# Hybrid diffusion step: the RWKV recurrence of all heads as one stage of 20 steps

## The edit

The four heads become one stage with one stream per engine and 20 steps, written out. There is no loop over heads, no barrier between them, and step c prepares step c+1 across a head's end too. What stood ahead of and behind each head's steps is cut into pieces, and `beside(h, n, gap)` on PE, ACT and DVE says which piece stands in which of the nine gaps of step n of head h. Pieces of PE that need PSUM use banks 0 and 7 in turn (24 uses for each head); a use waits until ACT or DVE has read the use before it in that bank. Only the first head's pieces still stand ahead of all steps, and the last head's group norm behind them.

Further edits: Sigmoid is computed as Tanh of half the argument with 0.5x + 0.5 behind it on DVE; the reciprocal goes in four parts; the sum with the identity moves from GpSimd to DVE (`mask_first`) and the diagonal blocks go straight from PSUM by ACT (`last_x`). The context step leaves out the products with its zero state. Increments go to bank 5, levels to bank 2, corners to bank 6; `output` waits until the state is taken, and all of it now stands ahead of the first `lower`. The first `update` stands ahead of `pair_a`. State, parameters, up weights and y have two buffers.

The core of the diff (the pieces on the three engines, and the order of a step on PE; lines that only dispatch are drawn together, conditions on the first and the last step dropped):

```diff
-        def head_pair(h, more):
-            with stage(nc, "up_loaded", "rkv_ready", ...) as st, nc.Block() as block:
...
-        with nc.Fori(0, H - 1) as h:
-            head_pair(h, True)
-        head_pair(H - 1, False)
+                        sp.wait_ge(side_ready[1], before(h - 1, V + 1) + 1)
                         sp.dma_start(w[:], g.ins["w_rw"][l, h + 1]).then_inc(g.w_rw_loaded, 16)
...
+                def side(h, i):
+                    if before(h, i):
+                        pe.wait_ge(side_taken[i % 2], before(h, i))
+                    return g.ps[:, 7 * (i % 2), :]
+                def project(h, i, q):
...
+                    for k in (2 * q, 2 * q + 1):
+                        m = mm(bank, w[:, k, which, :], g.hT[:, k, half(p)], start=k == 0, stop=k == KB - 1)
...
+                def beside(h, n, gap):            # PE
+                    if n == 0:
+                        if gap == 2: values(h)
+                        if 3 <= gap < 7 and more: project(h, K, gap - 3)
+                        if gap >= 7 and more: project(h, K + 1, gap - 7)
+                    if n == 1:
+                        if gap < 2 and more: project(h, K + 1, gap + 2)
+                        if gap == 3 and h: turn_back(h - 1)
+                        if gap >= 5 and more: project(h, R, gap - 5)
+                    if n == 2:
+                        if gap < 4 and more: project(h, R + 1, gap)
+                        if gap == 4: bonus_sums(h)
+                        if gap == 6 and more: norm_sums(h)
+                        if gap == 8 and more: ups(h, UPA)
+                    if n == 3:
+                        if gap == 1 and more: ups(h, UPA + 2)
+                        if gap == 2: up_gate(h)
+                        if gap in (3, 4) and more: ups(h, UPW + 2 * (gap - 3))
+                        if gap >= 5 and more: project(h, V, gap - 5)
+                    if n == 4 and gap < 4 and more: project(h, V + 1, gap)
...
+                    start_inverse(c); solve(c - 1);    beside(h, n, 0)
+                    third_power(c);   increment(c - 1); beside(h, n, 1)
+                    eighth_power(c);  output(c - 1);    beside(h, n, 2)
+                    lower(c, 0);      beside(h, n, 3)
+                    update(c, 0);     pair_a(c + 1, 0); lower(c, 1); pair_a(c + 1, 1); beside(h, n, 4)
+                    update(c, 1);     token_major(c + 1); lower(c, 2); pair_b(c + 1, 0 and 1); beside(h, n, 5)
+                    update(c, 2);     right_side(c);    beside(h, n, 6)
+                    halfway(c);       corners(c + 1, 0); beside(h, n, 7)
+                    edges(c);         corners(c + 1, 1); beside(h, n, 8)
...
+                def beside(h, n, gap):            # ACT: copies of the projections not shown
+                    if n == 0 and gap == 8 and h: group_root(h - 1)      # Sqrt
+                    if n == 2 and gap == 6 and more: roots(h)            # Sqrt, ahead of edges(c)
+                    if n == 3 and gap == 0 and more: sigmoids(h, UPA)    # Tanh, ahead of thirds(c)
+                    if n == 3 and gap == 1 and more: sigmoids(h, UPA + 2)
+                    if n == 3 and gap in (3, 4) and more: sigmoids(h, UPW + 2 * (gap - 3))
...
+                def beside(h, n, gap):            # DVE: gap 1, 2, 3 stand ahead of the masks of the three levels
+                    if n == 0: gap 2: centre(h - 1, 0);  gap 3: centre(h - 1, 1)
+                    if n == 1: gap 1: centre(h - 1, 2);  gap 2: finish(h - 1);  gap 3: parameters(h + 1), mix_k(h + 1)
+                               gap 4: bonus_products(h), square_k(h + 1)
+                    if n == 2: gap 3: bonus_values(h);   gap 4: inverse_norm(h + 1, 0)
+                    if n == 3: gap 1: inverse_norm 1, 2; gap 2: inverse_norm 3, keys 0
+                               gap 3: rates, keys 1, 2;  gap 4: decays, keys 3, 4, 5
+                    if n == 4: gap 1: mix(h + 1, 0);     gap 3: mix_v(h + 1)
```

More of the change, by code:

```diff
@@ L1293, in _ @@
[L1293 to L1316, removed]
@@ new lines, in _ @@
+                ups(-1, UPA)
+                ups(-1, UPA + 2)
+                norm_sums(-1)
+                ups(-1, UPW)
+                ups(-1, UPW + 2)
+                for p in range(2):
+                    for q in range(4):
+                        project(-1, V + p, q)
+                for d in range(2):
+                    pair_a(0, d)
+                token_major(0)
+                corners(0, 0)
+                for d in range(2):
+                    pair_b(0, d)
+                corners(0, 1)
@@ new lines, in _ @@
+                parameters(0)
+                mix(0, 1)
+                square_k(0)
+                mix(0, 0)
+                rates(0)
+                for part in range(4):
+                    inverse_norm(0, part)
+                for part in range(3):
+                    keys(0, part)
+                decays(0)
+                sums(0)
+                for part in range(3, 6):
+                    keys(0, part)
+                factors(0)
+                mask_near(0)
+                mask_upper(0)
@@ new lines, in _ @@
+                mask_first(0)
+                mask_b(0)
+                mix_v(0)
+                dve.wait_ge(st.zeroed, 3)
+                for c in range(M):
+                    h, n, ahead = c // NC, c % NC, c + 1 < M
+                    if ahead:
+                        sums(c + 1)
+                    fourth(c)
+                    if c:
+                        take_state(c - 1)
+                        scale_state(c)
+                    beside(h, n, 1)
+                    mask_level(c, 0)
+                    if c:
+                        take_output(c - 1)
+                    if ahead:
+                        factors(c + 1)
+                    beside(h, n, 2)
+                    mask_level(c, 1)
+                    if ahead:
+                        mask_near(c + 1)
+                        mask_upper(c + 1)
+                        mask_first(c + 1)
+                    beside(h, n, 3)
+                    mask_level(c, 2)
+                    if ahead:
+                        mask_b(c + 1)
+                    beside(h, n, 4)
@@ L1880, in route @@
+                take_state(M - 1)
+                take_output(M - 1)
+                for part in range(3):
+                    centre(H - 1, part)
+                finish(H - 1)
 def route(nc, g, l):
```

1196 lines of the change are left out of this document (690 added, 506 removed).

## The program it belongs to

```python
r, k, v = heads(r), heads(k), heads(v)                  # projections, after centred_shift_mix
w = jnp.exp(-DECAY_SCALE * jax.nn.sigmoid(w_raw))       # decays, two directions
a = jax.nn.sigmoid(a_pre)
kk = k * rw_kk_s;  kk = kk * lax.rsqrt(jnp.sum(kk * kk, -1, keepdims=True) + 1e-12)
kt = k * (1.0 + (a - 1.0) * rw_ka);  kka = kk * a
def step(S, inp):
    sk = jnp.einsum('bhvk,bhk->bhv', S, kk_t)
    S = S * w_t - sk[..., None] * kka_t + v_t[..., None] * k_t
    return S, jnp.einsum('bhvk,bhk->bhv', S, r_t)
bonus = jnp.sum(r * kt * rw_rk, -1, keepdims=True) * v  # summed over the directions
y = (head_layer_norm(y_f + fl(y_b), rw_ln_g) + bonus) * g
```

## The kernel as it stood

| | us |
|---|---|
| median of three runs | 5116.66 |
| the profiled execution | 5112.02 |
| its span, first to last instruction | 5109.9 |
| heads 0 to 2 of layer 0, first step to first step of head 3 | 591.6 |
| head 3 of layer 0, first step to last output | 139.6 |
| heads 0 to 2 of layer 1 | 591.7 |

### Profiler output for the unedited kernel

How to read it: one execution, slowest core, us unless ns; L and a number is a source line. 1 busy time by engine, 2 the same in 40 slices (tenths; PEclk the granted TensorE clock), 3 DMA queues, 4 the chain that set the end, 5 groups by cost and what they waited for, 6 DMA issues and landing times. The chain is left out here.

```text
span 5109.9 us, 82286 instructions
## 1 busy us (share of the span) xinstructions
PE 4111.3 (80%) x34320; PEld 2764.8 (54%) x34320; DVE 1705.5 (33%) x3996; ACT 1034.5 (20%) x2290; POOL 240.5 (5%) x256
## 2 busy tenths in 40 slices
PE   5776677787787995999966766777877889959998
PEld 3554446575666863444344644565755778634443
DVE  1435435435433213111125344354354322231111
ACT  2222322222222101000022223232222221010000
POOL 0000000000000000111100000000000000001111
PEclk8887778897888997999978976888978899979999
DMA  5200000000002215999851000000000022169998
GB/s 218 94 33 15 29 27 16 16 2 16 3 3 85 75 51 210 387 395 398 326 223 58 33 26 30 14 16 16 2 16 3 3 85 84 41 241 394 396 395 312
DMA packets 78378, 611.74 MB, mean 120 GB/s; under 512 B 12756, under 2 KB 30164, under 8 KB 41444
## 3 DMA queue, kind: packets, MB, share of 16 engines
q1 hardware_dynamic: 65764, 583.88, 28.8%
q0 software_dynamic: 12288, 23.07, 2.1%
HBM read 581.19 MB, written 30.97 MB: 120 GB/s over the span
## 5 line engine op out<-in xcount | busy, mean ns | idle before, releaser
L2021 PE MATMUL ps<-expert_w,expert_xT 128*64 128x512 f32 x2048 | 457.8, 600 | 3.3 <-DVE expert_xT L2110 3.3
L1013 PE MATMUL ps<-merge_h_high,merge_w_high 128*128 128x320 f32 x768 | 264.3, 344 | 57.4 <-DVE merge_w_low L1050 57.4
L2021 PEld LDWEIGHTS ps<-expert_w,expert_xT 128*64 128x64 f32 x2048 | 142.3, 138 | 288.4 <-issue 284.6
L786 PE MATMUL ps<-w_da,hT 128*128 128x384 f32 x640 | 226.5, 519 | 30.8 <-PEq L128 30.8
L289 PE MATMUL ps<-hT,w_ml 128*128 128x320 f32 x768 | 227.9, 460 | 18.7 <-PEq L128 18.7
L1014 PE MATMUL ps<-merge_h_low,merge_w_high 128*128 128x320 f32 x768 | 242.4, 316 | 0.0
L1015 PE MATMUL ps<-merge_h_high,merge_w_low 128*128 128x320 f32 x768 | 241.8, 315 | 0.0
L1133 PE MATMUL ps<-hT,w_rw 128*128 128x320 f32 x768 | 224.9, 444 | 13.2 <-DMA w_rw<-in_w_rw 13.2
L2026 PE MATMUL ps<-expert_w,expert_xT 128*32 128x256 f32 x4096 | 234.3, 380 | 0.0
L2021 PE MATMUL ps<-expert_w,expert_hT_l 128*64 128x512 f32 x1024 | 226.8, 595 | 0.5 <-ACT expert_hT_l L2095 0.5
L1018 PE MATMUL ps<-yT,merge_w 128*128 128x320 f32 x768 | 222.1, 432 | 0.0
(11 more groups left out here) (406 smaller groups left out, 7330.5 us busy)
## 6 DMA issues: line engine op xcount, KB each, us to landing
expert_w<-in_w_expert SPq DMA_DIRECT2D x192, 2048.0 KB, 17.6
merge_w<-in_w_merge SPq DMA_DIRECT2D x16, 2304.0 KB, 8.8
w_mod_ring<-in_w_mod SPq DMA_DIRECT2D x32, 1024.0 KB, 6.9
w_mod_first<-in_w_mod SPq DMA_DIRECT2D x8, 2048.0 KB, 13.7
w_ml<-in_w_ml SPq DMA_DIRECT2D x8, 2048.0 KB, 7.5
w_da<-in_w_da SPq DMA_DIRECT2D x8, 1536.0 KB, 6.5
w_rw<-in_w_rw SPq DMA_DIRECT2D x8, 1536.0 KB, 6.5
w_out<-in_w_out SPq DMA_DIRECT2D x8, 1024.0 KB, 9.7
```

The lines of the kernel that those rows point to most:

```text
L786: m = nc.tensor.matmul(g.ps[:, t, 0:3 * P], g.hT[:, k, tile(t)], w[:, k, :], start=k == 0, stop=k == KB - 1)
L1013: nc.tensor.matmul(bank, high[:, k], xh, start=q == 0 and k == 0, stop=False)
L2021: m = mm(g.ps[64 * n:64 * n + 64, bank, :], lhs, w[:, j, kk, 512 * n:512 * n + 512], start=first, stop=last)
```

## Measured

The edit saved 6.4% of the run time.

| | before | after |
|---|---|---|
| median, us | 5117.64 (four runs, 5113.64 to 5119.95) | 4789.72 (four runs, 4787.83 to 4795.7) |
| ratio | | 0.9364, 95% interval 0.9352 to 0.9376 |
| profiled execution, its span | 5112.02, 5109.9 | 4795.7, 4793.9 |
| last output of head 3, layer 0 | 1539.8 | 1384.7 |

The account below looks back on a forecast made before the run. PE's dependent products bound the steps, DVE's work the stretches between heads. Heads of 160 instead of 197.2 us, plus 9.6 and 1, save 122.2 per layer, 244.4 in all: 4872 us, range 4790 to 5005.

Parts of the forecast that it names:

- 4.0 in all, which leaves 22.1 of PE's own work: One 26.1 us step read before the change: PE waits four times, 4.0 us together, and works for 22.1.
- the 147.1 forecast: PE's own work per new head: five steps at 22.1 us, plus 37.7 moved in, less about 1.1 for the context step.
- first rival: PE fills everything: dense work holds the clock, each piece covers a wait; a head takes 150 us, total 4803; chance 0.15.
- The pieces' 37.7: PE work per head moved into steps: projections 26.3 us, up products 6.25, sums over pairs 2.5, transposes 2.7.
- Waits of a plain step: PE's remaining waits inside a step, 2.2 us, 11.0 per head, of which moved work covers 5.0, leaving 6.0.
- Late places: Four gaps where moved DVE or ACT work delays PE: 1.2, 1.4, 1.2 and 1.0 us, 4.8 per head.
- Hand-overs: Passing the two PSUM banks between uses, 24 times per head, taken at 0.1 us each, 2.2 per head.
- second rival: Pieces cover no waits and passing the two PSUM banks stops PE: 178 us per head, total 5001; chance 0.18.
- Costed at nothing: Moved DVE and ACT work thought covered by PE, including the identity sum on DVE, 0.69 us per step, 28 if uncovered.
- third rival: Table loads at the skill page's price: 1.38 us more for two loads per head, 17 in all, total 4889; chance 0.03.
- four pieces late by their lengths: Argument against dense work filling every wait: four moved pieces in the steps delay PE, 4.8 us per head.
- Head 3 and the first head: Per layer, the last head takes 130 us against 139.6, saving 9.6; the first inverse starts 1 us earlier.

## Review

### Why the prediction was right, and where it was not

- **The step that failed** is "4.0 in all, which leaves 22.1 of PE's own work". The subtraction took out the waits and left in what the longest of them does to the clock. At 2.4 GHz the work is 20.25 with the new order alone, and in the changed kernel 21.64 less a piece of 1.4. Five steps, 5 x (22.1 - 20.25) = 9.2 per head, are the difference between the 147.1 forecast and the 138.0 measured. A head of 148.3 lies outside the forecast's own 153 to 168; that the total still meets the end of the range is owed to the first rival, which the range takes in, and not to the sum. The pieces' 37.7 stood: 138.0 - 5 x 20.25 + 1.1 for the context step is 37.9.
- **Waits of a plain step**: 2.2 forecast, 2.8 measured. The factors' 2.24 became 0.92 (0.9 forecast), the mask's 0.46 (0.55), the middle copy's 0.43 (0.25), the edges' 0.68 (0.5), the state's 0.27 (near nothing).
- **Late places**: step 1 gap 3 1.22 (1.2), step 2 gap 6 1.37 (1.2), step 4 gap 3 2.02 (1.4), step 3 gap 0 nothing (1.0): 4.6 for 4.8. The second came by another way than forecast: the next inverse does not wait; the up product ahead of it does, for the bank that the first Sqrt has yet to read. Moving the other two returned more than their waits, as the clock of heads 0 to 2 rose from 0.98 to 1.00.
- **Hand-overs** were dear at 2.2 per head: the projection's 288 instructions in three heads waited for 0.2 us in all, by the group of its line below. The one hand-over that PE waits for is that up product, 1.37, counted with the late places. The second rival (178 per head) falls with that.

```profile
L1334 PE MATMUL ps<-hT,w_rw 128*128 128x320 f32 x288 | 94.7, 451 | 0.2
```

- **Costed at nothing**: the sum with the identity on DVE. Where the third mask was late it cost nearly its 0.69 (2.02 against 1.35; 11 us in all); with the late places moved, taking it back gained nothing that the medians can tell (14 more, 1 more).
- **Table loads**: 1.28 each, with no drain to be seen. The load begins 0.01 after the last copy ends, and the copies of the edges follow the roots by 0.03:

```profile
1044.50 0.27 ACT L1765 COPY rw_half_way<-ps 128x128 f32<-128x128 f32 x1 [1.16 <-PE ps L1511]
1044.78 1.28 ACT L1666 ACT_TABLE_LOAD   x1
1046.08 1.09 ACT L1666 ACTIVATE rw_sq<-ps,const 128x322 f32<-128x322 f32 x2
1047.20 0.55 ACT L1770 COPY rw_F<-ps 64x128 f32<-64x128 f32 x2
```

So the third rival's price did not come. The Trainium skill, page "ScalarE: Activation LUTs", section "What ACT_TABLE_LOAD costs", has the same 1.28 for the load; its drain of 1.38 is not in these rows.

- **The first rival** ("dense work holds the clock, and each piece covers a wait", 150 per head) is what came nearest, with 148.3. The argument against it, "four pieces late by their lengths", was true and priced rightly. But the rival's reason is only half of what happened: by it pieces cover nearly all waits, and PE is still idle for 10.2 per head, near the forecast's 13.0. The clock made the difference, inside the steps.
- **Two halves, one gain.** Order alone 105, the rest alone 250, together 328 in place of 355 (in the heads 112 and 252, together 315 in place of 364). Most of what is missing is busy time of PE: per layer the order takes 33.5 off it in the old stages, and 14.2 on top of the rest of the change, where heads 0 to 2 already run at 0.97 without it and little clock is left to win:

```profile
808.10:1273.80 465.70, 423.45 (x6072) 325.60 (x6071) 245.29 (x540) 162.36 (x396) 0.00 (x0) 0.97 0.03 11
```

- **Head 3 and the first head**: 10.1 for 9.6, by luck. The forecast's 130 is 26.0 per step; four steps took 24.2 to 24.9, and the last, to its last output, 30.9. The first inverse came 1.9 later in place of 1 earlier; that wasn't followed up.

Open: what decides whether the clock falls behind a wait of 1.4 to 2.0. The same wait was followed by 1.2 GHz in one kernel and not in its neighbour, and differences of 10 to 20 us between such kernels hang on it. Nor is the length of a single wait all: in head 3 of the kernel with the moved places 3.4 us at 1.2 GHz begin 0.7 after a wait of 0.91 (1250.2). The Trainium skill, page "TensorE: Matmul & The Clock Gate", section "A second HAM failure mode: psum-queue depth-cycling", tells of a kernel whose short idle times between groups of products make the clock swing between its two levels; these traces show such swings behind waits of 0.91 to 2.24, and no rule for when.

### What to carry to other kernels

Before a stretch's work is taken as "length less waits", look at the granted clock within it: a wait of two microseconds in each step may cost nearly twice its length, and then reordering or filling that wait, even with products nobody reads, pays more than the wait. Work moved into such waits can cost little (39.5 us of products left out made the heads 10 shorter and the kernel no faster). When PE is nearly full, take out its longest waits together and judge by the whole: removing one of them alone made the heads of this kernel 11 slower.

### What the runs showed of the hardware that was not expected

- Five useless products per step made the kernel 43 us faster (5117.1 to 5074.4).
- 1.2 GHz follows single waits as short as 1.37 us, once even one of 0.91, and takes 32 products of 64x64 from 1.17 to 2.00.
- With a wait of 1.37 removed, the clock fell for 10 to 17 us behind another wait of 2.02, where it had fallen for 3.4 at most, and the heads became 11 us slower.
